# The last expert's output reaches the tokens by one-hot products, and the other rows are fetched earlier

## The diff under test

The last expert's y is no longer stored to HBM. Two 128x128 one-hot matrices (`last_pick`) are made beside those of expert 0 and turned by TensorE (`slot_of`). Behind the last expert TensorE makes four F32 products of `slot_of` with `y_rows`, which put each row in its token's place, and VectorE adds these with the weight `last_weight`. The rows of the seven other experts are fetched by the same four indirect DMAs, now as soon as the last expert has used its last weights in the first two chunks of the ring; rows of the last expert count with weight 0 there. The output is stored in four pieces of 128x512 instead of two of 128x1024.

```diff
@@ -292,6 +292,7 @@
     add(("count",))
     add(("te", 0))
     add(("te", 1))
+    add(("slot",))
     return of, used
@@ -369,6 +370,9 @@
 ROUNDS = PASSES * N_EXPERTS
+LAST = N_EXPERTS - 1
 def build(nc, x, meta_tokens, bias_table, onehot, mask_row, consts, params, w_in, w_out, w_gate, w_up, w_down,
           e_gate, e_up, e_down, out, dist_dram, y_dram, x_dram):
     bank_of, bank_uses = plan_banks()
@@ -516,6 +520,14 @@
         beyond = part([P, 2, N_EXPERTS])
         chosen = part([P, 4, N_EXPERTS])
         row_of = part([P, 4])
+        stored = part([P, 4])
+        stored_row = part([P, 4])
+        stored_weight = part([P, 4])
+        last_weight = part([P, 2])
+        last_pick = y_rows[:, 0:2 * CAP].rearrange("p (t c) -> p t c", t=2)
+        slot_of = logits_t
         assert sum(sizes[:4]) + arena_at[0] <= hid_end
         h_flat = H[:, :, :].rearrange("p k t -> p (k t)")
@@ -527,6 +539,7 @@
         most = sb("most", [P, 2], I32)
         row_u = sb("row_u", [P, 4], U32)
+        taken_u = sb("taken_u", [P, 4], U32)
         taken_rows = ring[:, 0:2, :].rearrange("p a (b d) -> p (a b) d", d=D)
         ps = [ctx.enter_context(nc.psum_tensor(f"bank{b}", [P, 512], F32)) for b in range(8)]
@@ -577,7 +590,12 @@
         y_stored = sem("y_stored")
         row_taken = [sem(f"row_taken{j}") for j in range(4)]
         first_added = sem("first_added")
-        out_ready = sem("out_ready")
+        taken_rows_known = sem("taken_rows_known")
+        last_picked = sem("last_picked")
+        rows_added = sem("rows_added")
+        last_made = sem("last_made")
+        last_added = sem("last_added")
+        later_rows_known = sem("later_rows_known")
         unit_rounded = sem("unit_rounded")
         unit_split = sem("unit_split")
         unit_read = sem("unit_read")
@@ -746,13 +764,18 @@
             sp.wait_ge(count_ready, 1)
             count = sp.value_load(most[0:1, 0:1])
             with sp.If(count > CAP):
+                sp.wait_ge(rows_added, 2)
                 with sp.Fori(1, PASSES) as p:
                     with sp.Fori(0, N_EXPERTS) as e:
                         stream_expert(p * N_EXPERTS + e, e, False)
-            for t in range(2):
-                sp.wait_ge(out_ready, t + 1)
-                sp.dma_start(out[0, t * P:(t + 1) * P, :], acc[:, t, :]).then_inc(out_stored, 16)
-            sp.wait_ge(out_stored, 32)
+                sp.wait_ge(rows_added, 4)
+            for n in range(4):
+                half, t = n // 2, n % 2
+                cols = slice(half * WIDE, (half + 1) * WIDE)
+                sp.wait_ge(last_added, n + 1)
+                sp.dma_start(out[0, t * P:(t + 1) * P, cols], acc[:, t, cols]).then_inc(out_stored, 16)
+            sp.wait_ge(out_stored, 64)
         @block.tensor
@@ -1118,6 +1141,11 @@
             for half in range(2):
                 key = ("te", half)
                 close(gather(half, open_job(key)), key)
+            key = ("slot",)
+            pe.wait_ge(last_picked, 1)
+            o = open_job(key)
+            pe.transpose(o[:, 0:P], last_pick[:, 0, :], ident)
+            close(pe.transpose(o[:, P:2 * P], last_pick[:, 1, :], ident), key)
             for half in range(2):
                 drained(pe, ("te", half))
@@ -1215,9 +1243,22 @@
             expert(0)
             with pe.Fori(1, N_EXPERTS) as e:
                 expert(e)
+            for b in range(4):
+                pe.wait_ge(bank_drained[b], N_EXPERTS * EXPERT_USES[b] + bank_uses[b])
+            drained(pe, ("slot",))
+            for half in range(2):
+                b = EXPERT_JOB[f"y{half}"][0]
+                pe.wait_ge(bank_drained[b], N_EXPERTS * EXPERT_USES[b] + bank_uses[b])
+                for t in range(2):
+                    pe.matmul(ps[2 * half + t][:, :], slot_of[:, t * P:(t + 1) * P],
+                              y_rows[:, half * WIDE:(half + 1) * WIDE], start=True, stop=True).then_inc(last_made, 1)
             pe.wait_ge(count_ready, 1)
             count = pe.value_load(most[0:1, 0:1])
             with pe.If(count > CAP):
+                pe.wait_ge(last_added, 4)
                 with pe.Fori(N_EXPERTS, ROUNDS) as i:
                     expert(i)
@@ -1494,6 +1535,7 @@
             act.wait_ge(count_ready, 1)
             count = act.value_load(most[0:1, 0:1])
             with act.If(count > CAP):
+                act.wait_ge(last_made, 4)
                 with act.Fori(N_EXPERTS, ROUNDS) as i:
                     expert(i, 0, False)
                     copy_y(i)
@@ -1787,6 +1829,10 @@
                 ins = V.tensor_scalar(pick[:, t, :], const("iota"), cur[:, 1, t:t + 1], cur[:, 0, t:t + 1],
                                       ALU.is_equal, ALU.mult)
             ins.then_inc(pick_ready, 1)
+            for t in range(2):
+                ins = V.tensor_scalar(last_pick[:, t, :], const("iota"), rv[:, 1, t, LAST:LAST + 1],
+                                      rv[:, 0, t, LAST:LAST + 1], ALU.is_equal, ALU.mult)
+            ins.then_inc(last_picked, 1)
             for n in range(1, SLOTS):
                 split_expert_unit(n, 0)
             for i in range(4):
@@ -1821,6 +1867,21 @@
             step(V.tensor_tensor(chosen[:, 2:4, :], two[:, :, :], row_no[:, :, :], ALU.mult))
             step(V.tensor_reduce(row_of[:, :], chosen[:, :, :], AX.X, ALU.add))
             V.tensor_copy(row_u[:, :], row_of[:, :]).then_inc(rows_known, 1)
+            def stored_rows(op, bound, known):
+                step(V.tensor_scalar(stored[:, :], row_of[:, :], bound, None, op))
+                step(V.tensor_tensor(stored_row[:, :], row_of[:, :], stored[:, :], ALU.mult))
+                step(V.tensor_tensor(stored_weight[:, :], rt[:, 6:10], stored[:, :], ALU.mult))
+                V.tensor_copy(taken_u[:, :], stored_row[:, :]).then_inc(known, 1)
+            stored_rows(ALU.is_lt, float(LAST * CAP), taken_rows_known)
+            for t in range(2):
+                step(V.tensor_tensor(last_weight[:, t:t + 1], one[:, t, LAST:LAST + 1], rt[:, 6 + t:7 + t], ALU.mult))
+                step(V.scalar_tensor_tensor(last_weight[:, t:t + 1], two[:, t, LAST:LAST + 1], rt[:, 8 + t:9 + t],
+                                            last_weight[:, t:t + 1], ALU.mult, ALU.add))
+            o = full(dve, ("slot",))
+            drain(V.tensor_copy(slot_of[:, :], o[:, 0:2 * P]), ("slot",))
             def expert(i, first_unit):
@@ -1862,20 +1923,34 @@
             expert(0, SLOTS)
             with dve.Fori(1, N_EXPERTS) as e:
                 expert(e, 0)
+            def add_rows(before):
+                for t in range(2):
+                    a = acc[:, t, :]
+                    for j in (t, 2 + t):
+                        dve.wait_ge(row_taken[j], 16 * (before + 1))
+                        ins = V.scalar_tensor_tensor(a, taken_rows[:, j, :], stored_weight[:, j:j + 1], a, ALU.mult,
+                                                     ALU.add)
+                        if j < 2:
+                            ins.then_inc(first_added, 1)
+                            dve.wait_ge(first_added, 2 * before + t + 1)
+                    ins.then_inc(rows_added, 1)
+                    dve.wait_ge(rows_added, 2 * before + t + 1)
+            add_rows(0)
+            for n in range(4):
+                half, t = n // 2, n % 2
+                a = acc[:, t, half * WIDE:(half + 1) * WIDE]
+                dve.wait_ge(last_made, n + 1)
+                V.scalar_tensor_tensor(a, ps[n][:, :], last_weight[:, t:t + 1], a, ALU.mult,
+                                       ALU.add).then_inc(last_added, 1)
             count = dve.value_load(most[0:1, 0:1])
             with dve.If(count > CAP):
+                stored_rows(ALU.is_ge, float(N_EXPERTS * CAP), later_rows_known)
                 with dve.Fori(N_EXPERTS, ROUNDS) as i:
                     expert(i, 0)
-
-            for t in range(2):
-                a = acc[:, t, :]
-                for j, g in ((t, rt[:, 6 + t:7 + t]), (2 + t, rt[:, 8 + t:9 + t])):
-                    dve.wait_ge(row_taken[j], 16)
-                    ins = V.scalar_tensor_tensor(a, taken_rows[:, j, :], g, a, ALU.mult, ALU.add)
-                    if j < 2:
-                        ins.then_inc(first_added, 1)
-                        dve.wait_ge(first_added, t + 1)
-                ins.then_inc(out_ready, 1)
+                dve.wait_ge(last_added, 4)
+                add_rows(1)
         @block.gpsimd
@@ -1982,12 +2057,10 @@
                     pool.wait_ge(bank_drained[b], n)
                 pool.dma_start(y_dram[bass.ds(i * CAP, CAP), :], y_rows[:, :]).then_inc(y_stored, 16)
-            def take_rows(rounds):
-                pool.wait_ge(y_stored, 16 * rounds)
-                pool.wait_ge(rows_known, 1)
+            def take_rows(rows):
                 for j in (0, 2, 1, 3):
-                    pool.indirect_dma_start(taken_rows[:, j, :], None, y_dram[0:rounds * CAP, :],
```

(18 more changed lines are left out.)

## What the kernel has to compute

```python
def moe_swiglu(h, w_router, w_gate, w_up, w_down):          # h: 256 real tokens matter, D_MODEL = 1024
    logits = (t @ w_router).astype(jnp.float32)
    top_v, top_i = lax.top_k(logits, TOP_K)                 # TOP_K = 2 of N_EXPERTS = 8
    gates = jax.nn.softmax(top_v, axis=-1)
    combine = jnp.sum(jax.nn.one_hot(top_i, N_EXPERTS) * gates[..., None], axis=1)
    for e in range(N_EXPERTS):
        ye = (jax.nn.silu(t @ w_gate[e]) * (t @ w_up[e])) @ w_down[e]    # D_FF_EXPERT = 3584
        out = out + combine[:, e:e + 1] * ye
...
h_res = h_res + f                                           # the residual
return h_res[:, N_META:]                                    # (1, 256, 1024), float32
```

## Baseline

| | before |
|---|---|
| median of 3 runs (lowest, highest) | 1512.08 us (1509.78, 1513.97) |
| the profiled execution's own time | 1510.53 us |
| its span | 1509.0 us |
| PE busy (matmul) | 1434.7 us, 95% of the span |
| DVE busy | 1183.4 us, 78% |
| ACT busy | 1015.0 us, 67% |
| POOL busy | 107.5 us, 7% |
| granted TensorE clock, mean | 0.979 |
| share of the chain that ended last | PE 64%, issue 3%, DVE 3%, ACT 1% |
| HBM read, written | 420.54 MB, 16.87 MB |

### One profiled run, no edit

One profiled execution on the slowest core, in us unless ns is written; L12 is line 12 of the kernel. 1 busy time (PEld: TensorE's weight loads), 2 busy tenths in 40 slices (PEclk: granted clock), 3 DMA queues, 4 the chain that ended last, 5 costly groups with the idle time before them and its releaser, 6 DMA issues.

```text
span 1509.0 us, 22814 instructions
## 1 busy us (share of the span) xinstructions
PE 1434.7 (95%) x7750; PEld 1231.4 (82%) x7750; DVE 1183.4 (78%) x1485; ACT 1015.0 (67%) x1347; POOL 107.5 (7%) x107
## 2 busy tenths in 40 slices
PE   6989899999988899999999999999999999999994
PEld 5878899999877788788878878878878878887883
DVE  5767555544867599988989989989899988898984
ACT  4465444433564487788787787777878778878772
POOL 0470000000153010000000000000000000000001
PEclk8989999999998999999999999999999999999997
DMA  9800595545310699999999999999999999999942
GB/s 320 199 1 1 220 369 186 170 166 189 112 56 1 226 401 393 395 396 392 394 395 392 377 358 392 365 359 394 382 349 391 375 366 377 381 364 367 393 157 99
DMA packets 207320, 438.27 MB, mean 290 GB/s; under 512 B 7000, under 2 KB 55300, under 8 KB 207256
## 3 DMA queue, kind: packets, MB, share of 16 engines
q1 hardware_dynamic: 200400, 412.18, 75.2%
q0 software_dynamic: 6304, 23.78, 4.5%
q10 hardware_dynamic: 552, 1.47, 0.3%
HBM read 420.54 MB, written 16.87 MB: 290 GB/s over the span
## 4 chain that ended last, share of the span: by engine, by line
PE 64%; issue 3%; DVE 3%; ACT 1%; DMA 0%; POOLq 0%; DVEq 0%; POOL 0%; ACTq 0%
PE bank L1162 14%; PE bank L1160 14%; PE bank L1161 13%; PE bank L1187 6%; PE bank L1189 6%; PE bank L1188 6%; PE bank L1172 1%; ACT w_hi L1428 1%; DVE te_lo L1796 0%; PE bank L1128 0%; PE bank L979 0%; PE bank L982 0%; PE bank L981 0%; DMA ring<-y_scratch,row_u 0%; DVE hid_lo L1853 0%
## 5 line engine op out<-in xcount | busy, mean ns | idle before, releaser
L1757 DVE TENSOR_TENSOR w_lo<-ring,w_hi 128x1024 fp32r<-128x1024 f32 x672 | 798.6, 1220 | 97.2 <-ACT w_hi L1428 82.6
L1428 ACT CAST w_hi<-ring 128x1024 fp32r<-128x1024 f32 x672 | 699.4, 1053 | 172.5 <-PE bank L1162 94.6
L1160 PE MATMUL bank<-w_hi,te_hi 128*128 128x512 f32 x896 | 353.4, 394 | 1.4 <-issue 1.4
L1162 PE MATMUL bank<-w_hi,te_lo 128*128 128x512 f32 x896 | 350.0, 391 | 0.0
L1161 PE MATMUL bank<-w_lo,te_hi 128*128 128x512 f32 x896 | 349.0, 389 | 0.0
L1162 PEld LDWEIGHTS bank<-w_hi,te_lo 128*128 128x128 f32 x896 | 168.2, 188 | 35.8
L1160 PEld LDWEIGHTS bank<-w_hi,te_hi 128*128 128x128 f32 x896 | 168.3, 188 | 35.3 <-issue 1.6
L1161 PEld LDWEIGHTS bank<-w_lo,te_hi 128*128 128x128 f32 x896 | 168.4, 188 | 34.2
L1187 PE MATMUL bank<-w_hi,hid_hi 128*128 128x512 f32 x448 | 179.2, 400 | 2.3 <-DVE hid_lo L1853 2.3
L1521 DVE TENSOR_TENSOR t_lo<-ring,t_hi 128x1024 fp32r<-128x1024 f32 (+1 forms) x87 | 102.9, 1198 | 98.2 <-ACT t_hi L1253 98.1
L1189 PE MATMUL bank<-w_hi,hid_lo 128*128 128x512 f32 x448 | 176.9, 395 | 0.0
(11 more groups left out here) (219 smaller groups left out, 1805.0 us busy)
## 6 DMA issues: line engine op xcount, KB each, us to landing
ring<-in_w_exp_gate SPq DMA_DIRECT2D x112, 1024.0 KB, 7.7
ring<-in_w_exp_up SPq DMA_DIRECT2D x112, 1024.0 KB, 7.9
ring<-in_w_exp_down SPq DMA_DIRECT2D x112, 1024.0 KB, 7.6
ring<-in_w_in SPq DMA_DIRECT2D x14, 1024.0 KB, 8.3
ring<-in_w_ffn_gate SPq DMA_DIRECT2D x11, 1024.0 KB, 11.9
ring<-in_w_ffn_up SPq DMA_DIRECT2D x11, 1024.0 KB, 11.0
x_scratch<-work POOLq DMA_DIRECT2D x2, 4352.0 KB, 27.7
ring<-in_w_out SPq DMA_DIRECT2D x8, 1024.0 KB, 6.2
```

Source lines behind the costliest of these rows:

```text
L1160: pe.matmul(o[:, :], te_hi[:, k, :], hi[:, cols], start=k == 0, stop=False)
L1162: ins = pe.matmul(o[:, :], te_lo[:, k, :], hi[:, cols], start=False, stop=k == KT - 1)
L1428: nc.scalar.copy(w_hi[:, n % SLOTS, :], unit_weights(n)).then_inc(unit_rounded, 1)
L1757: V.tensor_tensor(w_lo[:, n % SLOTS, :], unit_weights(n), w_hi[:, n % SLOTS, :].bitcast(F32), ALU.subtract).then_inc(unit_split, 1)
```

## Measured

Run time went down by 0.59%.

| | before | after |
|---|---|---|
| median (lowest, highest; runs) | 1510.58 us (1509.24, 1513.97; 8) | 1501.36 us (1499.87, 1504.56; 8) |
| the profiled execution's own time, span | 1510.53 us, 1509.0 us | 1499.87 us, 1498.3 us |
| last weight splits begin (DVE) | 1483.09 us | 1483.09 us |
| last add ends (DVE) | 1505.88 us | 1493.54 us |
| from there to the end of the span | 3.12 us | 4.76 us |

The ratio is 0.9941, 95% interval [0.9932, 0.9951]: about 8.9 us faster (the two medians differ by 9.2 us). The two spans differ by 10.7 us. The eight runs of the kernel before have a lower median, 1510.58 us, than the first three of them alone, 1512.08 us.

What follows compares the result with a forecast made beforehand. The tail behind the last expert bounds; TensorE's products and VectorE's adds bound the new one. Gain 12.3 us, less about 1.5 at expert 0's start and 0.5 for loop exit, net about 10.3: 1512.1 becomes 1501.8 us, between 1498.5 and 1505.5.

Steps and rivals of the forecast that it cites:

- the last store: End of the tail: the last store needs the same 3.1 us as before, so the end is near 1496.7 us.
- the start of expert 0: Ahead of expert 0: added operations and a wider copy take about 2.2 us; TensorE may stand still about 1.5 us.
- TensorE leaving its loop: Behind the last expert: 0.5 us added for TensorE's exit from its loop.
- Main cause: Tail behind the last expert: y store, its landing and fetches leave the path, a gain of 12.3 us.
- The two chains of the new tail: Behind the last expert: TensorE's four F32 products end near 1492.8 us, VectorE's adds near 1493.6 us.
- The rival of slower: Fetches inside last expert (4 us), start (3 us), loop exits (8 us): about 1515 us; slower by over 0.3%, chance 0.02.

## Review

### Why the prediction came out right, and which of its terms did not

The forecast of 1501.8 us met the measured 1501.36 us, and the mechanism was right, but the closeness is in part luck. The time before was taken as 1512.1 us, the median of three runs, and is 1510.58 us over eight; the gain was put at 10.3 us and is 8.9 us by the ratio (9.2 us between the medians). These two errors nearly cancel. Within the gain, one term was too small (the last store, by 1.6 us) and two were too large (the start of expert 0, by 0.6 to 0.9 us, and TensorE leaving its loop, by 0.5 us).

**Main cause: right.** The prediction had the gain come from taking the last expert's round trip through HBM off the path, and it does. Before, the last add ended 22.79 us behind the start of the last weight splits, now 10.45 us. With the products taken out and the last y stored and fetched again, while the other rows still came early, it was 20.13 us, and the kernel took 1510.03 us against 1510.78 before (ratio 0.9998 [0.9989, 1.0008]). With the products kept and the fetches made late it was 17.23 us, and 1506.94 us in all. So neither part carries the gain alone: the early fetches without the products bring the last add forward by 2.66 us, the products with late fetches by 5.56 us, both together by 12.34 us. While both waits are there, each one hides behind the other.

**The two chains of the new tail: right.** The prediction had the fourth product end near 1492.8 us and the last add near 1493.6; the trace shows 1492.77 and 1493.54. It priced an F32 product of 512 columns at 0.85 us from the router's 256-column products; the trace has four in 3.69 us. The four adds of fetched rows took 5.24 us, which is its price of 1.3 us each (its sum counted 5.4 us for them, 0.2 too much; its four products add up to 3.4 us where it counted 3.6). It named VectorE as the later chain; in fact VectorE bounded the first of the last adds and TensorE the last one, with nearly the same end.

**The last store: the term that was mis-sized.** The prediction carried over 3.1 us from the last add to the end. It took 4.76 us, and 4.69 us in a second trace. The size of the pieces is not the reason: with two stores instead of four it was 4.94 us. The second pass, which these inputs never enter, is: with that pass and the branch around it taken out of the program, it was 2.45 us, and the kernel took 1498.5 us against 1501.4 on the same chip. How the second pass does it is not shown in full. In the changed kernel one packet of each of the two queues that the profile calls instruction queues (q8 and q14) moves among the output's packets, 0.02 and 0.01 MB, and behind them output packets trickle on singly for 2 us. The page "Runtime: NRT & Kernel Launch" of the Trainium skill, section "Instruction fetch mechanics", says that engines refill their instructions in blocks of 16 KiB over a DMA queue, and that a taken branch out of the loaded blocks forces such a fetch; the packets of q8 agree with this (39 in the whole span with 0.64 MB, 16 KB each), those of q14 do not in size (25 with 0.20 MB, 8 KB each). In the kernel before, such packets moved between 1486 and 1491 us, under the last matmuls and the start of y's store, and none met the output (SyncE's wait for it: 2.3 us). The eight traces order themselves so: no instruction packet while the output moves, 1.7 to 2.3 us of wait; packets of q14 alone, 2.6 and 3.3 us; one of each, 3.9 to 4.1 us. That it is the packets themselves that delay the output is argued from this order and not shown: taking the pass out removed the fetches and the code together, and y's store in the kernel before also ends in single packets for 0.9 us with the instruction packets only ahead of it.

**The start of expert 0: priced at twice what it cost.** The prediction let TensorE stand still for 1.5 us because nine more small operations (the diff has eight there) and a wider copy keep VectorE from its splits. From the second low part of expert 0's tokens, VectorE's last step on them, to the start of the last weight splits the kernel before took 959.82 us, those with the added work 960.39 to 960.68 us, and the kernel before with that work alone 960.58 us: 0.6 to 0.9 us. The operations and the wide copy did take VectorE 1.9 us for the 2.2 forecast (526.13 to 528.06 us), but what TensorE waited at expert 0's fifth weight unit was about 0.5 us (529.42 instead of 528.95). The further 0.5 us for TensorE leaving its loop did not show: the first of its four one-hot products began 0.08 us behind the last product of the expert.

**The rival of slower: wrong.** It had the fetches under the last expert hold up VectorE's splits. They held up nothing: TensorE is busy for 40.00 of 40.00 us there, before and after, and the stretch of the paragraph above is 960.39 us with the fetches made late and 960.49 us with them early.

In sums of the two spans: 12.34 us gained up to the last add, 1.64 us lost at the last store, 10.70 us net; the 0.67 us lost at the start were made up by an execution that reached the router 0.67 us earlier. The median moved by less, 8.9 us by the ratio, as the traced execution of the changed kernel was the fastest of its eight (1499.87 us). A second trace, with 1501.47 us near the median, shows TensorE's gather for expert 0 lasting 5.44 us instead of 3.81, at a granted clock of 0.50 instead of 1.00.

### What to carry to other kernels

If the last result of a loop goes through HBM only to be rearranged, a one-hot product from SBUF can take it off the tail: here 3.7 us of matmul replaced 3.5 to 3.9 us of waiting for the store, about 5 us of fetch and the issues between, and it paid in full only once everything else in the tail had been moved forward too. A tail that becomes short brings what was hidden in the old wait up against the last transfer, here the end of the kernel lost 2.3 us to a pass that is never entered, most likely to the instruction fetches for it; when a last store is priced from the old trace, look whether instruction packets moved during the old one. Work added ahead of a saturated loop is paid once, less what the engine behind it still has in hand: here 1.9 us more on VectorE became 0.6 to 0.9 us. And when two executions of one kernel differ by more than the effect in question, compare the granted clock stretch by stretch: one stretch at half clock made 1.6 us here.

### What the runs showed of the hardware that was not expected

- One packet of each instruction queue among 1 MB of output goes with a wait of 3.9 to 4.1 us for the last piece, against 1.7 us (256 KB pieces) and 2.3 us (512 KB pieces) without any. The last piece itself took 4.3 us to land in both traces of the changed kernel, and 2.0 to 2.2 us per piece without the second pass.
- The gather of 32 F32 matmul pieces takes either 3.81 us or 5.31 to 5.44 us, on different executions, of one and the same program too. The granted clock was 1.00 in that stretch in the five short ones and 0.50 in the three long ones, at about 400 GB/s of weights in either case. TensorE had stood still for 0.91 us ahead of the gather in all eight; what decides whether the clock falls is open.
- A store can end in single packets without an instruction packet among its own: y's store in the kernel before did so for 0.9 us, with instruction packets 0.6 us ahead of its first data.
- With no instruction packet among the output, the end came 2.45 us behind the last add with pieces of 256 KB (no second pass) and 3.12 us with pieces of 512 KB (the kernel before). The two kernels differ in more than the pieces, so the size as the cause is not shown.
